# VectorE's order of work in the slots of a projection: the side work ahead of the low part of the weights two items on

### What does this kernel compute?

```
proj = jnp.einsum('bsd,dc->bsc', h, even_w_in[e])
a_q, a_kv, a_g, a_z, b_q, b_k, b_v, b_z, m_q, m_z = split_cols(proj, EVEN_SPLITS)
...
x = x + jnp.einsum('bsc,cd->bsd', y, w_out[i])
```

### Which lines change?

In a projection that has side work, VectorE's slots other than the last are put in another order: what was deferred, then the eviction of the column block before (in the second slot of a block), then the step of the side work, then the low part of item n+2, then turns and norm parts. No instruction is added or taken away, and the other engines' queues stay as they are. Output projections, projections without side work and the last slot of each projection keep their order.

```diff
-                    ahead(4 * (g.first + i) + j, i == len(g.widths) - 1 and j == 3)
+                    n, last = 4 * (g.first + i) + j, i == len(g.widths) - 1 and j == 3
+                    if side is not None and not last:
+                        settle()
+                        if j == 1 and i > 0:
+                            evac(i - 1)
+                        st.side(side, n)
+                        ahead(n)
+                        if turned and i + j == 0:
+                            turn_pair(turned)
+                        if normed:
+                            norm_part(4 * i + j, len(g.widths) == 1)
+                        if turning and i == len(g.widths) - 1 and j in turning[1]:
+                            turn_pair(turning[0])
+                        continue
+                    ahead(n, last)
...
-                    if i == len(g.widths) - 1 and j == 3:
+                    if last:
...
-                    st.side(side, 4 * (g.first + i) + j)
+                    st.side(side, n)
```

### What did one profiled run look like?

One profiled execution on the slowest core, in us unless ns is written; L12 is line 12 of the kernel. 1 busy time (PEld: TensorE's weight loads), 2 busy tenths in 40 slices (PEclk: granted clock), 3 DMA queues, 4 the chain that ended last, 5 costly groups with the idle time before them and its releaser, 6 DMA issues. The chain is left out here.

```text
span 3141.9 us, 41649 instructions
## 1 busy us (share of the span) xinstructions
PE 3003.1 (96%) x16258; PEld 2576.6 (82%) x16258; DVE 1890.5 (60%) x2383; ACT 1363.6 (43%) x1511; POOL 5.3 (0%) x8
## 2 busy tenths in 40 slices
PE   8999978899998999999899999999999999999998
PEld 6878777789877788877899988878888888888887
DVE  4546775555676544565568988855555445554445
ACT  4543454444444343345434444433344344434344
POOL 0000000000000000000000000000000000000000
PEclk9999999899999999999999999999999999999999
DMA  6554435145442555444345455565655655545553
GB/s 249 187 189 175 175 129 175 59 163 188 161 169 103 178 184 183 165 155 161 129 156 184 164 186 206 203 234 187 241 187 187 241 196 188 189 175 194 207 191 143
DMA packets 94113, 560.54 MB, mean 178 GB/s; under 512 B 10552, under 2 KB 26544, under 8 KB 31920
## 3 DMA queue, kind: packets, MB, share of 16 engines
q1 hardware_dynamic: 73152, 522.03, 47.1%
q10 hardware_dynamic: 20848, 36.95, 3.1%
HBM read 543.15 MB, written 15.73 MB: 178 GB/s over the span
## 5 line engine op out<-in xcount | busy, mean ns | idle before, releaser
L2052 DVE TENSOR_TENSOR w_lo<-raw,w_hi 128x2048 fp32r<-128x2048 f32 (+2 forms) x500 | 1130.7, 2262 | 1100.7 <-ACT w_hi L1354 1095.8
L1354 ACT ACTIVATE w_hi<-raw 128x2048 fp32r<-128x2048 f32 (+2 forms) x500 | 945.6, 1892 | 1182.8 <-PE ps L767 414.5
L765 PE MATMUL ps<-w_hi,hT 128*128 128x512 f32 (+3 forms) x1344 | 523.6, 390 | 28.9 <-DVE w_lo L2052 28.4
L767 PE MATMUL ps<-w_hi,hT 128*128 128x512 f32 (+3 forms) x1344 | 515.4, 383 | 0.0
L766 PE MATMUL ps<-w_lo,hT 128*128 128x512 f32 (+3 forms) x1344 | 515.1, 383 | 0.0
L1226 PE MATMUL ps<-hT,w_hi 128*128 128x512 f32 x1536 | 486.4, 398 | 1.2 <-DVE x L2982 0.7
L1268 PE MATMUL ps<-w_hi,c_hi 128*128 128x512 f32 x1024 | 401.1, 392 | 11.9 <-DVE c_lo L2942 11.9
L1270 PE MATMUL ps<-w_hi,c_lo 128*128 128x512 f32 x1024 | 399.8, 390 | 0.0
L1269 PE MATMUL ps<-w_lo,c_hi 128*128 128x512 f32 x1024 | 399.8, 390 | 0.0
L1230 PEld LDWEIGHTS ps<-hT,w_lo 128*128 128x128 f32 x1536 | 289.2, 188 | 68.5
L765 PEld LDWEIGHTS ps<-w_hi,hT 128*128 128x128 f32 x1344 | 255.6, 190 | 80.3 <-DVE w_lo L2052 23.5
(11 more groups left out here) (274 smaller groups left out, 3324.6 us busy)
## 6 DMA issues: line engine op xcount, KB each, us to landing
raw<-in_w_u_t SPq DMA_DIRECT2D x128, 1024.0 KB, 4.8
raw<-in_w_v SPq DMA_DIRECT2D x128, 1024.0 KB, 5.2
raw<-in_w_in_2.0 SPq DMA_DIRECT2D x32, 1024.0 KB, 4.7
raw<-in_odd_w.0 SPq DMA_DIRECT2D x20, 1024.0 KB, 4.7
raw<-in_even_w.3608 SPq DMA_DIRECT2D x16, 1024.0 KB, 4.9
raw<-in_w_out.0 SPq DMA_DIRECT2D x16, 1024.0 KB, 4.8
raw<-in_w_out.1 SPq DMA_DIRECT2D x16, 1024.0 KB, 4.8
raw<-in_w_out_2.0 SPq DMA_DIRECT2D x16, 1024.0 KB, 4.8
```

The lines of the kernel that those rows point to most:

```text
L765: pe.matmul(o, hi, wh, start=(j + k == 0), stop=False)
L767: mm = pe.matmul(o, lo, wh, start=False, stop=(j == 3 and k == 3))
L1354: act.activation(w_hi[:, s % 2, 0:size], raw[:, s, 0:size], ACT.Copy).then_inc(hi_done, 1)
L2052: dve.tensor_tensor(w_lo[:, s % 2, 0:size], raw[:, s, 0:size], w_hi[:, s % 2, 0:size].bitcast(F32), ALU.subtract).then_inc(lo_done, 1)
```

### What were the times without the change?

| | us |
|---|---|
| median of 3 runs | 3142.95 (3141.54 to 3145.56) |
| the profiled execution | 3144.03 |
| its span | 3141.9 |
| TensorE busy, matmuls | 3003.1 (96%) |
| VectorE busy | 1890.5 (60%) |
| ScalarE busy | 1363.6 (43%) |

### What was expected?

Matmuls fill 96% of the span, so only TensorE's idle time and clock could move the time. Ten places summed to +11.2 us on a median of 3142.95, written as 3154; range 3146 to 3162.

### What happened to the run time?

The edit hardly moved the run time (+0.37%).

The changed kernel takes 3153.98 us (median of 7 runs, 3153.13 to 3155.15); the kernel before, timed beside it, 3142.99 (7 runs, 3141.51 to 3145.56). The ratio is 1.0037, with a 95% interval of 1.0027 to 1.0046. The forecast was 3154, slower. The sign, the size and most of the places were right. Yet the profile shows a composition that I had not forecast: fewer waits, and more time at half clock.

A forecast was written before the change was run, and what follows sets the result against it.

The forecast's parts named there:

- place 1: g_m[0], slots 0 to 5: squares and sums, a norm square and heads ahead of the low part; +3.9 us.
- 3: g_b, slot 17: squares of half the width, behind an eviction; +1.2 us.
- 4: g_b, slots 24 to 28: squares and sums cost time, but a double low part comes 1.0 earlier; −0.9 us.
- 7: g_ci, slots 0 to 5: squares and sums 1.9, less a hand-over wait and an absorbed part; +1.4 us.
- 8 with 9: g_c: slots 21 to 28, relu steps and squares and sums, +1.4 us; slots 30 to 32, a smaller stall, −0.3.
- Place 10: g_cz, slots 36 and 37: top-k rounds and mask run in idle time; −1.0 us of waiting, −1.7 of clock.
- Place 2: g_akv, slots 0 to 3: squares and sums 1.6, and heads ahead of slot 3's low part 1.1; +2.7 us.
- Place 5: g_aq, slot 31: VectorE waits for c_hi behind ScalarE's split and two DMA issues; +1.1 us.
- Place 6: g_gz, slots 45 to 53: memsets, copies, heads and gate go ahead of low parts; +3.4 us.
- The rival that the clock makes it dearer: Four falls of the clock, at places 1, 6 and 10, add 6.8 us: 3160.9; chance 0.20.
- Faster: Rival: side work between low parts vanishes into idle time everywhere, saving 13.8 us: 3129; chance 0.07.
- no change: Rival: slack of 1.0 us a slot and existing waits swallow the new ones: 3143 to 3149; chance 0.13.

The follow-up runs named there:

- two buffers: Changed kernel with two scratch buffers in place of one for squares beside g_m[0] and memory queries beside g_akv and g_ci: 3148.82 us.
- the mixed version: Kernel before with the eviction ahead in all side-work slots, the side step ahead only outside most slots where VectorE's meets ScalarE's: 3136.92 us.

### Why was the prediction right, and where it was not?

**The mechanism** was right. The low part is late in the slots where VectorE waits for ScalarE's side step, and where heads stand behind such a wait. VectorE's timeline in g_m[0] slot 0, changed kernel:

```profile
122.78 0.69 DVE L2282 TENSOR_REDUCE small<-work 128x4 f32<-128x512 f32 x1 [4.54 <-ACT work L1492]
124.16 0.69 DVE L2282 TENSOR_REDUCE small<-work 128x4 f32<-128x512 f32 x1 [0.70 <-ACT work L1492]
124.77 2.28 DVE L2052 TENSOR_TENSOR w_lo<-raw,w_hi 128x2048 fp32r<-128x2048 f32 x1
```

VectorE is idle for 4.54 us with a low part that it could do from 120.8 on. The pair ends at 124.85 (124.9 forecast) and the low part at 127.05 (127.3). Places 1, 3, 4, 7, 8 with 9, and 10 came within 0.5 us in waits.

**Two terms were mis-sized**, both too dear, and one came out in another form.

- *Place 2*, slot 3 of g_akv: +1.1 forecast, −0.4 measured. The heads did go ahead of the low part. But I took the time that ScalarE is late (7.70) for fixed. In the changed kernel the split at 193.72 has 6.12 us of issue ahead of it: the same issues kept ScalarE idle for 1.6 us less. It is not a fixed gain either: with the new order in g_akv they took 6.12, 6.32, 6.76 and 7.24 us in four traces and the wait was 2.8 to 3.9; in seven with the old one 7.2 to 8.0, and the wait 2.7 to 3.5. So the term lies near zero, and not at 1.1. What makes the issues shorter was not found.
- *Place 5*, slot 31 of g_aq: +1.1 forecast, nothing measured. I put split, two DMA issues and c_hi one behind the other. ScalarE's timeline, changed kernel, slot 31:

```profile
366.01 1.92 ACT L1354 ACTIVATE w_hi<-raw 128x2048 fp32r<-128x2048 f32 x1 [3.52 <-PE ps L767]
366.02 0.82 ACTq L1343 DMA_DIRECT2D gsm<-in_nsa_qk_gain  x2
367.83 0.70 ACT L1573 ACTIVATE c_hi<-work 128x256 fp32r<-128x256 f32 x2
```

  The issues run in the shadow of the split, and c_hi starts as it ends. The low part then runs from 369.01 to 371.30, 5.3 behind the start of the split and not 6.35. That is the deadline of 5.24, near enough.
- *Place 6*, g_gz: +3.4 forecast, +1.7 in waits, +3.7 in time. Its places came as named (461.20, 481.26, 487.82, 505.56). The size was right; that the waits show half of it lies with the kernel before. Its wait of 2.08 at 483.24 is hardly there in another execution of the same program (new order in g_ci, g_c and g_cz alone), whose clock fell in the item ahead of it:

```profile
482.54 0.40 PE L765 MATMUL ps<-w_hi,hT 128*128 128x344 f32 x1 [0.53 <-DVE w_lo L2052]
```

  Against that one the waits of g_gz grew by 3.3. From the item at 442 us to the one at 494 the seven traces with the old order in g_gz, side step and eviction, take 51.9 to 52.4 us, whether or not they have this stay; the four with the new one take 56.0 to 56.1.

**The clock** is where the forecast was thin: −1.7 forecast, +6.4 of TensorE's busy time measured. Waits were 5.5 us too many, busy time 8.1 too little, and other waits took 4.4. These are not three independent errors, since a stay that falls ahead of a wait only shortens the wait. In time the ten places came to +10.2 where I had +11.2. What I had left out is the stay behind the new wait of place 1 (+1.6 on that place); it was offset by places 2 and 5 (−1.4 and −1.1) and smaller misses. That the median was hit within 0.2 us is this offset, and luck. Part of the busy time was free. In the eight items of slots 36 to 43 TensorE waits for ScalarE anyhow. The same stretch, kernel before and changed (busy us of PE, PEld, DVE, ACT, POOL, then the granted clock):

```profile
400.20:433.30 33.10, 21.17 (x163) 17.57 (x162) 23.92 (x48) 20.43 (x42) 0.00 (x0) 1.00 0.36 121
```

```profile
407.60:440.40 32.80, 23.79 (x162) 19.52 (x161) 23.97 (x48) 20.13 (x42) 0.00 (x0) 0.90 0.36 120
```

TensorE is busy for 2.6 us more and the stretch is no longer: the wait for L1480 is 9.0 in place of 11.9. The two stays in it are not the change's: the other execution of the same program (the new order in g_ci, g_c and g_cz alone) has them too, from 399 and 426 us on. The changed kernel paid for stays elsewhere, such as the one behind the new wait at 127 us (granted clock 0.51 from 127.2 to 130.6).

**Place 10's clock term had a reason that doesn't hold.** The stay behind 928 us did go (the granted clock is 1.00 from 936.2 to 944.0 us). I had said that a wait of 1.1 us should not bring it. But with the new order in g_m[0] alone the wait there is the old one, and the clock stays up too. TensorE at that place and the window behind it, in that run:

```profile
931.61 0.50 PE L765 MATMUL ps<-w_hi,hT 128*128 128x512 f32 x1 [1.94 <-DVE w_lo L2052]
```

```profile
930.00:934.50 4.50, 2.90 (x13) 2.40 (x14) 4.40 (x8) 1.66 (x1) 0.00 (x0) 1.00 0.40 135
```

A wait of 1.94 us had a stay behind it in the kernel before and none here, and half of what the missing stay saves comes back as a wait of 0.86 before the item at 938.20, which the slower clock had hidden. Three more traces with the old order there look the same (waits of 1.9 and 0.8 to 0.9, no stay). So the term was right against the kernel before as profiled, −2.9 in time; against those four it is −2.4.

**The rivals.** The rival that the clock makes it dearer had a size of 6.8 us where busy time grew by 6.4, but not by its places: of its four falls the one behind the first wait of place 1 came as a cost, the one behind the heads there (2.51) did not come, the one behind 487.82 came without adding to place 6 in time, and the fall of place 10 went; 2.6 of the 6.4 were free. It gave 3160.9, and the runs lie 6 us below. "Faster" and "no change" fell: the chain of squares and sums is not over early, and of the places that they needed only 4, 9 and 10 gained. My rise "from 28.4 to about 45 us" was too high even by my own sum (28.4 + 12.9 = 41.3); 35.8 was measured.

**What stays open.** The parts tried alone give +4.8, +2.0, +2.6 and +0.1 in their medians, together +9.5 of the 11.0; g_b and g_aq were not tried alone. Over all runs the median follows the waits (+7.4 gave +11.0; +6.2 with two buffers gave +6.4 on the kernel before; +2.7 gave +2.6; −2.5 gave −5.4), with 0 to 4 us beside them. For the changed kernel most of that is the stay of place 1 and the 1.6 us that the waits of g_gz hide. What places a stay at half clock was not found, and of the +6.4 us of this execution only the 1.6 of place 1 come with the new order in trace after trace.

### What carries over to other kernels?

Before work is put ahead of a transfer's or a matmul's prerequisite, ask what it waits for, not how long it takes: a step that fits easily into idle time by its length (two sums of 0.68 us into 3.15) made the prerequisite 2 us late, because each sum waited for the other engine. Order the slots one by one; the same order gained in some slots and lost in others, and the mixed version beat both. When a forecast of a fraction of a per cent comes out, check its terms in the trace, and in time between the same two matmuls: waits alone made a large term, that of g_gz, look half its size, because the clock had been slow in one execution and not in the other.

### What did the runs show of the hardware?

The clock's stays at half speed do not follow from the wait ahead of them alone: after 2.51 us (149.13, changed kernel) the clock stayed up, after 2.04 and 2.05 (127 us, two kernels) it fell, and after 1.94 it did both. Nor are they tied to the program. The kernel with the new order in g_ci, g_c and g_cz alone is the kernel before up to some 700 us, and yet the same stretch, in the kernel before and in that one, reads

```profile
149.90:153.30 3.40, 3.40 (x16) 2.79 (x16) 2.36 (x2) 0.06 (x1) 0.00 (x0) 1.00 0.97 311
```

```profile
149.90:153.30 3.40, 3.40 (x10) 2.62 (x9) 1.83 (x2) 0.00 (x0) 0.00 (x0) 0.51 0.90 361
```

with TensorE busy all through it in both. One trace of each kernel can't tell what a kernel does to its stays from what differs between two executions. Where TensorE waits for another engine anyhow, they cost little or nothing: beside the wait of 0.53 us at 482.54 stands one of 2.08 at 483.24 in the kernel before, and in g_gz the two executions differ by 0.4 us.

DMA issues on ScalarE's queue start while an ACTIVATE ahead of them still runs (366.02 beside a split from 366.01 to 367.93), so a chain of times down one queue must not add them up. And the same run of issues held ScalarE's next split back by anything from 6.12 to 8.44 us: 7.2 to 8.0 in seven kernels with the old order in g_akv, 6.1 to 7.2 in four with the new one.
